# Layer 0's latent attention: four shared score banks, scores and exponentials issued earlier, the convolution in a bank of its own

## The chip, the cores and the metric

The kernel runs on all 8 NeuronCores of one Trainium2 chip. Each core works on its own share of the tokens, with its own copy of the weights and no exchange between cores. The time is that of the slowest core in device microseconds (us), as the median of several runs. A core has TensorE (PE; its weight loads are PEld), VectorE (DVE), ScalarE (ACT), GpSimd (POOL) and SyncE (SP). Every engine works its own instruction list off in order; semaphores tie them together. PE writes only to PSUM, which has eight banks of 128 x 512 float32, ps0 to ps7.

## The reference

Two layers of a trunk, for context tokens and for noisy latent tokens. Layer 0 runs a convolution module and differential attention side by side, then a dense SwiGLU network:

```python
def diff_attention(q, k, v, lam):
    s = einsum('bqhjd,bkhjd->bhjqk', qb, k) * DIFF_SUB_DIM ** -0.5
    p = softmax(s, axis=-1)
    w = p[:, :, 0] - lam * p[:, :, 1]
    return einsum('bhqk,bkhe->bqhe', w, v)

m = silu(cond) @ mod_w + mod_b                 # shift, scale, gate
h = rms_norm(x, norm_g[0]) * (1 + sc1) + sh1
conv_out = silu(layer_norm(depthwise_conv31(a * sigmoid(gt)) + conv_b))
o = rms_norm(diff_attention(q, k_all, v_all, lam), subln_g) * (1 - lam_init)
x = x + g1 * rms_norm(concat(conv_out, o) @ w_out, norm_g[1])
h = rms_norm(x, norm_g[2]) * (1 + sc2) + sh2
x = x + g2 * rms_norm((silu(gate) * up) @ w_down, norm_g[3])
```

## The kernel before

A core holds three groups of 512 tokens: g = 0 and 1 are context, g = 2 is latent. The five engine programs are written out by hand (`pe_program`, `act_program`, `dve_program`, `pool_program`, `sp_program`). Nothing is scheduled by a planner: the order of each engine is the order of the calls. A small class gives every result an event on its engine's counter (`pe_done`, `act_done`, `dve_done`), and a wait asks for a counter's value, so it is met once that engine has got to that place in its list. Python generators (`pull(filler, n)`) slip other work between the blocks of a stage.

The stage in question is the latent attention of layer 0, here called the stage. It has 8 passes, n = 0 to 7 (4 heads times 2 halves of 256 queries). A pass has 5 key tiles times 2 sub-heads, so 10 blocks, and the stage has 80 blocks u = 0 to 79; r = u % 10 is the place in the pass. For each block:

- `s0_scores(v)` (PE, L695) makes the scores of two blocks at once, 2v and 2v+1: a visit. It takes two banks in turn from the pool (0, 1, 2).
- `expo(("SS", u), ("PS", u), PP0, 512)` (ACT, L1016) takes a block's exponential from its bank, which is then free, into one of four SBUF buffers (`PP0`, called P buffers here).
- `s0_out(u)` (PE, L727) multiplies it with the values and adds it up in banks 4 and 5. After it, the block's P buffer is free.

A bank or a buffer is taken in rotation, and whoever takes it waits until its last holder is freed. In iteration u, PE issues the visit for blocks u+2 and u+3 (where u is even), fillers, and `s0_out(u)`; ACT issues the exponential of block u+2 and then its other work of the iteration. The fillers are:

- the convolution taps (PE, L708, bank 3): 31 taps in two passes, 6 of them at r = 0, 2 each at r = 1 to 5 or so; their diagonal weights are made by DVE (L1483);
- ten pieces of layer 1's modulation (PE, L422, 32 small matmuls, bank 6; read by DVE at L1443), at u = 2, 11, 20, 24, 32, 41, 50, 54, 62, 71;
- the norms of groups 0 and 1 (`both`): DVE adds (L1436, L1438) and scales (L1420, L1598), ACT squares (L976) and roots (L983, L987), PE sums in bank 7 (L402);
- the end of the pass before: at r = 0 DVE divides (`heads_apart`, L1502 to L1510), which frees banks 4 and 5 for the next `s0_out`; at r = 3 ACT takes the head's mean square (`head_root`, L1025 to L1029); at r = 4 DVE applies it (`heads_normed`, L1518) and makes a diagonal; at r = 6 PE transposes (`turned`, bank 6); at r = 7 ACT copies out (L1034).

Ahead of the first iteration stands the tail of the output projection of group 1 (`out_b`), whose mean squares are summed in bank 6 and taken by ACT in the first step of `nb` (`pull(nb, 1)`: L983 and L987). The step of `na` does the same for group 0 from bank 7.

Of the kernel before, what the change touches and what calls it, by code (L numbers as in the profile page):

```python
# [106 lines left out]
def pull(filler, n):  # L107

    for _ in range(n):
        next(filler, None)  # L110


def build_program():
# [159 lines left out]
    PS = Rotation([b[:, :] for b in banks])  # L273
# [6 lines left out]
    SS = Rotation([ss_t[:, i, :] for i in range(4)])  # L280
    DIAG = Rotation([diag_t[:, i, :] for i in range(2)])
    PP0 = Rotation([msb[:, 4096 + i * 512:4608 + i * 512] for i in range(4)])
# [92 lines left out]
    ALL = (0, 1, 2, 3, 4, 5, 6, 7)  # L375
    LAT = (0, 1, 7, 6, 4, 5, 2, 3)
    NORM_UNITS = 22
    SHIFT_DVE = (("b", 0, 0), ("b", 0, 1))
    S0_MODS = (2, 11, 20, 24, 32, 41, 50, 54, 62, 71)
    S0_NORMS = [0 if u % 10 in (0, 4, 8, 9) else 1 for u in range(80)]  # L380
# [2 lines left out]
    def pe_program(e):  # L383
# [7 lines left out]
        def bank(key, pool):  # L391
            turn[pool] = turn.get(pool, -1) + 1
            ap, old = PS.take(key, pool[turn[pool] % len(pool)])
            w.wait_ge(*freed(old))
            return ap
# [20 lines left out]
        def mod_piece(l, i, pool):  # L416
            wv = piece(("mod", l, i), 512)
            bk = bank(("mod", l, i), pool)
            w.wait_ge(*ready("sc"))
            for fc in range(4):  # L420
                for k in range(8):
                    m = e.matmul(bk[:, fc * 2:fc * 2 + 2], wv[:, k, fc * 128:(fc + 1) * 128], sc_t[:, 2 * k:2 * k + 2], start=k == 0, stop=k == 7)  # L422
            m.then_inc(*PE_DONE.mark(("used", ("mod", l, i)), ("mod", l, i)))
# [8 lines left out]
        def turned(key, pool):  # L432

            bt = bank((key, "T"), pool)
            w.wait_ge(*ready("tables"))
            w.wait_ge(*ready((key, "o")))
            ob = OB[(key, "o")]
            for qt in range(2):
                m = e.matmul(bt[:, qt * 128:(qt + 1) * 128], ob[:, qt * 128:(qt + 1) * 128], ident_t[:, :], start=True, stop=True)
            m.then_inc(*PE_DONE.mark((key, "T"), ("free", (key, "o"))))  # L440
# [212 lines left out]
        for n in range(8):  # L653
            c, t = n // 2, n % 2
# [29 lines left out]
        def s0_scores(v):  # L684

            n, b = divmod(v, 5)
            h, qh = divmod(n, 2)
            bs = [bank(("SS", 2 * v + j), (0, 1, 2)) for j in range(2)]
            w.wait_ge(*ready(("qS", h, "roped")))
            for t in range(2):  # L690
                kt = 2 * b + t
                w.wait_ge(*ready(("kS", 2 * h + kt // 4, "roped") if kt < 8 else ("ctx", 0)))
                for j in range(2):
                    pr = slice(j * 64, (j + 1) * 64)
                    m = e.matmul(bs[j][:, t * 256:(t + 1) * 256], kS[pr, h, kt * 128:(kt + 1) * 128], qS[pr, h, qh * 256:(qh + 1) * 256], start=True, stop=True)  # L695
                    if t == 1:
                        m.then_inc(*PE_DONE.mark(("SS", 2 * v + j)))

        def s0_taps():
            for c in range(4):  # L700
                bk = bank(("conv", 2, c), (3,))
                w.wait_ge(*ready(("zm", c)))
                for gi in range(4):
                    i = 16 + c * 4 + gi
                    j0, j1 = DGRP[gi]
                    w.wait_ge(*ready(("diag", i)))
                    for j in range(j0, j1):
                        m = e.matmul(bk, DIAG[("diag", i)][:, (j - j0) * 128:(j - j0 + 1) * 128], zS[:, c, j:j + 512], start=j == 0, stop=j == 30)  # L708
                        if j == j1 - 1:
                            m.then_inc(*PE_DONE.mark(("free", ("diag", i)), *([("conv", 2, c)] if gi == 3 else [])))  # L710
                        yield
# [23 lines left out]
        both = chain(na, nb)  # L735
        s0_scores(0)
        pull(out_b, 2)
        pull(na, 1)
        pull(nb, 1)
        for u in range(80):  # L740
            if u % 2 == 0 and u + 2 < 80:
                s0_scores(u // 2 + 1)
            if u in S0_MODS:
                mod_piece(1, S0_MODS.index(u), (6,))
            r = u % 10
            pull(taps, 6 if r == 0 else 2 if r <= 5 and (u // 10) % 2 == 0 else 2 if r <= 4 else 1 if r == 5 else 0)
            pull(both, S0_NORMS[u])
            s0_out(u)
            if r == 6 and u >= 10:
                turned(("O", 2, u // 10 - 1), (6,))  # L750
        pull(both, 2 * NORM_UNITS)
        sums = ln_sums(2, (3, 7))
        pull(sums, 4)
# [215 lines left out]
    def act_program(e):  # L969
# [269 lines left out]
        expo(("SS", 0), ("PS", 0), PP0, 512)  # L1239
        expo(("SS", 1), ("PS", 1), PP0, 512)  # L1240
        pull(out_b, 2)
        pull(na, 1)
        pull(nb, 1)
        for u in range(80):
            n, r = divmod(u, 10)
            if u + 2 < 80:
                expo(("SS", u + 2), ("PS", u + 2), PP0, 512)
            pull(both, S0_NORMS[u])
            if r == 3 and n:
                head_root(("O", 2, n - 1))  # L1250
            if r == 7 and n:
                s0_in(n - 1)
            if r == 6 and n % 2 == 1:
                conv_out(n // 2)
# [953 lines left out]
```

## Time and profile before

| | |
|---|---|
| median of 3 runs | 1324.88 us (1324.28 to 1325.11) |
| the profiled execution, whole | 1323.48 us |
| its span on the slowest core, core 3 | 1321.8 us |
| spans of the 8 cores | 1312.3 to 1321.8 us |
| PE busy over the span | 1161.8 us, 88% |
| ACT busy, DVE busy | 590.4 us, 541.8 us |
| first scores to last output of the stage | 303.9 to 416.5 us |

The times of a trace count from the first instruction of core 3. "Busy" is the time in which an engine works on something; a pause has in brackets how long it was and what ended it. The clock is the share of 2.4 GHz that PE was granted: 1.00 is 2.4 GHz, 0.50 is 1.2 GHz. Ends of matmuls are modelled, so the start of the next piece is the better mark of progress.

### The profile page before, as it was taken

The numbers are of one execution on the slowest core, as the hardware profiler recorded it, in microseconds if no ns is written. First come the engines' busy times: TensorE is split into PE (matmuls) and PEld (weight loads), VectorE is DVE, ScalarE is ACT, GpSimd is POOL, SyncE is SP. The second block draws the span as 40 slices with busy tenths as digits, with TensorE's granted clock in tenths as the row PEclk, the third lists the DMA queues.
The fourth block names the chain that finished last, engine by engine and source line by source line (L and its number), as shares of the span: only waits on it lengthen the run. The fifth ranks groups of instructions, "written<-read, shape, count | busy, mean of one in ns | idle before, by whom it ended". The sixth has DMA issues, their size and how long they took to land.

```text
span 1321.8 us, 21428 instructions; the slowest of 8 cores (1312.3 to 1321.8 us)
## 1 busy us (share of the span) xinstructions
PE 1161.8 (88%) x7570; PEld 581.9 (44%) x7570; DVE 541.8 (41%) x1128; ACT 590.4 (45%) x1135; POOL 94.6 (7%) x178
## 2 busy tenths in 40 slices
PE   1689889898878999999999999767879899999995
PEld 0233444344444444444444444324445455555543
DVE  1225676734665252021356013546774411012248
ACT  2345566356566643211355358455676412211132
POOL 1000001000000000000011011001000000000100
PEclk9689889998799999999999999879879999999998
DMA  9856986546564634352486678625203163335233
GB/s 179 167 158 149 191 150 104 87 65 99 101 105 80 109 58 81 64 96 40 71 138 103 128 136 140 116 49 90 54 1 64 24 100 60 64 64 98 44 69 135
DMA packets 37863, 126.65 MB, mean 96 GB/s; under 512 B 7680, under 2 KB 10880, under 8 KB 31360
## 3 DMA queue, kind: packets, MB, share of 16 engines
q0 software_dynamic: 27104, 103.43, 47.4%
q1 hardware_dynamic: 10656, 21.85, 4.9%
q8 instruction: 64, 1.05, 0.3%
q14 instruction: 39, 0.32, 0.1%
HBM read 217.16 MB, written 11.53 MB: 173 GB/s over the span
## 4 chain that ended last, share of the span: by engine, by line
PE 71%; DVE 10%; ACT 7%; issue 6%; DMA 6%; DVEq 0%; ACTq 0%; SPq 0%; POOLq 0%
PE ps L407 36%; PE ps L506 15%; PE ps L469 5%; PE ps L413 3%; DVE s_tdve L1436 2%; PE ps L402 2%; PE ps L708 2%; DMA s_ring<-modw 2%; PE ps L607 1%; DMA s_x<-xp 1%; DVE s_x L1438 1%; PE ps L422 1%; PE ps L727 1%; ACT s_m L1016 1%; DMA s_gnt<-gn 1%
## 5 line engine op out<-in xcount | busy, mean ns | idle before, releaser
L407 PE MATMUL ps<-s_h,s_ring 128*128 128x512 bf16 (+1 forms) x2736 | 569.8, 367 | 20.1 <-ACT s_h L994 7.3
L407 PEld LDWEIGHTS ps<-s_h,s_ring 128*128 128x128 bf16 x2736 | 267.8, 99 | 305.9 <-issue 40.1
L1610 DVE TENSOR_TENSOR s_r<-s_tact,ps 128x512 bf16<-128x512 f32 (+1 forms) x114 | 72.4, 636 | 363.5 <-PE ps L407 335.9
L506 PE MATMUL ps<-s_r,s_ring 128*128 128x512 bf16 (+1 forms) x912 | 185.4, 358 | 0.5 <-DVE s_m L1610 0.5
L1109 ACT ACTIVATE s_tact<-ps 128x512 f32<-128x512 f32 (+1 forms) x132 | 73.7, 559 | 231.5 <-PE ps L407 231.3
L998 ACT ACTIVATE s_m<-ps 128x512 f32<-128x512 f32 (+2 forms) x128 | 70.5, 551 | 148.8 <-PE ps L506 74.5
L506 PEld LDWEIGHTS ps<-s_r,s_ring 128*128 128x128 bf16 x912 | 89.0, 98 | 89.4 <-issue 1.2
L976 ACT ACTIVATE s_sqr<-s_m 128x512 bf16<-128x512 f32 (+1 forms) x104 | 60.6, 594 | 70.2 <-DVE s_m L1618 63.1
L469 PE MATMUL ps<-s_h,s_ring 128*128 128x512 bf16 (+1 forms) x384 | 86.6, 372 | 5.2 <-ACT s_m L998 3.2
L402 PE MATMUL ps<-s_sqr,s_ones 128*128 128x512 bf16 (+1 forms) x200 | 70.2, 388 | 23.8 <-ACT s_sqr L976 22.7
L1016 ACT ACTIVATE s_m<-ps 128x512 bf16<-128x512 f32 x112 | 61.7, 596 | 50.6 <-PE ps L695 33.4
L1436 DVE SCALAR_TENSOR_TENSOR s_tdve<-s_m,s_mpar,s_rstd 128x512 f32<-128x512 f32 (+1 forms) x96 | 67.3, 701 | 36.4 <-ACT s_rstd L987 36.4
L976 ACT ACTIVATE s_sqr<-s_x 128x512 bf16<-128x512 f32 (+1 forms) x96 | 56.5, 608 | 54.1 <-DVE s_x L1438 37.1
L1420 DVE SCALAR_TENSOR_TENSOR s_tdve<-s_x,s_mpar,s_rstd 128x512 f32<-128x512 f32 (+1 forms) x88 | 60.6, 722 | 31.1 <-ACT s_rstd L987 19.0
L1966 POOL DMA_DIRECT2D s_ring<-w_gu x66 | 34.9, 530 | 444.2 <-PE ps L407 208.1
L1438 DVE TENSOR_TENSOR s_x<-s_x,s_tdve 128x512 f32<-128x512 f32 (+1 forms) x96 | 62.2, 648 | 10.0
L1016 ACT ACTIVATE s_r<-ps 128x512 bf16<-128x512 f32 (+1 forms) x112 | 56.1, 565 | 18.8 <-PE ps L826 17.8
L469 PEld LDWEIGHTS ps<-s_h,s_ring 128*128 128x128 bf16 x384 | 37.3, 101 | 47.8 <-issue 13.3
L1618 DVE TENSOR_TENSOR s_m<-s_m,ps 128x512 f32<-128x512 f32 (+1 forms) x48 | 30.7, 642 | 55.6 <-PE ps L506 54.0
L422 PE MATMUL ps<-s_sc,s_ring 128*128 128x2 bf16 x768 | 23.2, 164 | 33.1 <-DMA s_ring<-modw 18.7
L994 ACT ACTIVATE s_h<-s_tdve,s_mpar 128x512 bf16<-128x512 f32 (+1 forms) x64 | 42.5, 690 | 8.0 <-DVE s_tdve L1420 7.7
L402 PEld LDWEIGHTS ps<-s_sqr,s_ones 128*128 128x128 bf16 x200 | 19.6, 99 | 54.9 <-issue 39.5
(134 smaller groups left out, 1036.4 us busy)
## 6 DMA issues: line engine op xcount, KB each, us to landing
s_ring<-w_gu POOLq DMA_DIRECT2D x66, 512.0 KB, 7.1
s_ring<-modw POOLq DMA_DIRECT2D x24, 1024.0 KB, 10.6
s_ring<-w_down POOLq DMA_DIRECT2D x48, 352.0 KB, 5.7
s_ring<-w_in POOLq DMA_DIRECT2D x10, 1024.0 KB, 10.6
s_ring<-w_out POOLq DMA_DIRECT2D x8, 1024.0 KB, 10.0
s_x<-xp SPq DMA_DIRECT2D x2, 2048.0 KB, 21.3
s_ring<-w_q POOLq DMA_DIRECT2D x4, 1024.0 KB, 10.1
yT<-s_x SPq DMA_DIRECT2D x16, 256.0 KB, 2.0
```

The costliest lines, as they stand in the source:

```text
L402: e.matmul(bk[:, 0:W], ones_t[:, :], SQ[(key, "sq", c)][:, 0:W], start=c == 0, stop=c == 7).then_inc(*PE_DONE.mark(*ev))
L407: m = e.matmul(out, wv[:, k, c0:c0 + 128], h[:, k, s0:s0 + W], start=k == 0, stop=k == 7)
L469: m = e.matmul(bk[:, 0:W], wv[:, k, (c % 4) * 128:(c % 4 + 1) * 128], hT[:, g, k, 0:W], start=k == 0, stop=k == 7)
L506: m = e.matmul(bk[:, 0:W], wv[:, j, :], hid(l, j, g, W), start=j == 0, stop=j == JH - 1)
L976: e.activation(out=buf[:, 0:W], in_=src, func=AF.Square, bias=0.0, scale=1.0).then_inc(*ACT_DONE.mark((key, "sq", c)))
L998: e.activation(out=out, in_=src, func=AF.Copy, bias=0.0, scale=1.0).then_inc(*ACT_DONE.mark(*marks, ("free", ev)))
L1016: e.activation(out=p[:, 0:W], in_=PS[key][:, 0:W], func=AF.Exp, bias=0.0, scale=0.125).then_inc(*ACT_DONE.mark(pkey, ("free", key)))
L1109: e.activation(out=t[:, 0:W], in_=PS[key][:, 0:W], func=AF.Silu, bias=0.0, scale=1.0).then_inc(*ACT_DONE.mark(key + ("silu",), ("free", key)))
L1420: e.scalar_tensor_tensor(t[:, 0:W], x, par(l, n, c, g), RS[(key, "rstd")][:, 0:W], ALU.mult, ALU.mult).then_inc(*DVE_DONE.mark((key, "t", ...
L1436: e.scalar_tensor_tensor(t[:, 0:W], M[:, g, c, 0:W], par(l, 2 if kind == "m" else 5, c, g), RS[(key, "rstd")][:, 0:W], ALU.mult, ALU.mult) ...
L1438: e.tensor_tensor(xT[:, g, c, x0:x0 + W], xT[:, g, c, x0:x0 + W], t[:, 0:W], ALU.add).then_inc(*DVE_DONE.mark(("x", key, c), ("free", (key ...
L1610: e.tensor_tensor(hid(l, j, g, W), TA[ks][:, 0:W], PS[ku][:, 0:W], ALU.mult).then_inc(*DVE_DONE.mark(("hid", l, g, j), ("free", ku), ("fre ...
```

## The change

- Scores, modulation pieces and transposed heads of the stage all take their banks in one rotation from (0, 1, 2, 3). The taps go from bank 3 to bank 6.
- One more visit is issued ahead of the loop, and in iteration u PE issues the visit for blocks u+4 and u+5.
- ACT issues one more exponential ahead of the loop, and in iteration u that of block u+3. The number of P buffers stays four.

```diff
+    S0_BANKS = (0, 1, 2, 3)
...
-            bs = [bank(("SS", 2 * v + j), (0, 1, 2)) for j in range(2)]
+            bs = [bank(("SS", 2 * v + j), S0_BANKS) for j in range(2)]
...
-                bk = bank(("conv", 2, c), (3,))
+                bk = bank(("conv", 2, c), (6,))
...
         s0_scores(0)
         pull(out_b, 2)
+        s0_scores(1)
         pull(na, 1)
         pull(nb, 1)
         for u in range(80):
-            if u % 2 == 0 and u + 2 < 80:
-                s0_scores(u // 2 + 1)
+            if u % 2 == 0 and u + 4 < 80:
+                s0_scores(u // 2 + 2)
             if u in S0_MODS:
-                mod_piece(1, S0_MODS.index(u), (6,))
+                mod_piece(1, S0_MODS.index(u), S0_BANKS)
...
             if r == 6 and u >= 10:
-                turned(("O", 2, u // 10 - 1), (6,))
+                turned(("O", 2, u // 10 - 1), S0_BANKS)
...
         expo(("SS", 1), ("PS", 1), PP0, 512)
         pull(out_b, 2)
+        expo(("SS", 2), ("PS", 2), PP0, 512)
         pull(na, 1)
         pull(nb, 1)
         for u in range(80):
             n, r = divmod(u, 10)
-            if u + 2 < 80:
-                expo(("SS", u + 2), ("PS", u + 2), PP0, 512)
+            if u + 3 < 80:
+                expo(("SS", u + 3), ("PS", u + 3), PP0, 512)
```

In the lists below, line numbers of the changed kernel are one (PE) or two (ACT) higher than before. The first place is ACT's list at the start of the stage: the exponentials of blocks 0 and 1 (ps0, ps1), the end of `out_b`, the two roots of `na` (ps7) and `nb` (ps6), and the next exponentials. Before:

```order
L1016 ACTIVATE s_m<-ps0 128x512 [waits pe_done]
L1016 ACTIVATE s_m<-ps1 128x512 [waits pe_done]
L998 ACTIVATE s_m<-ps3 128x512 [waits pe_done]
L976 ACTIVATE s_sqr<-s_m 128x512 [waits act_done] x2
L983 ACTIVATE s_tact<-ps7 128x512
L987 ACTIVATE s_rstd<-s_tact 128x512 [waits act_done]
L983 ACTIVATE s_tact<-ps6 128x512 [waits pe_done]
L987 ACTIVATE s_rstd<-s_tact 128x512 [waits act_done]
L1016 ACTIVATE s_m<-ps2 128x512 [waits pe_done]
L1016 ACTIVATE s_m<-ps0 128x512 [waits pe_done]
L1016 ACTIVATE s_m<-ps1 128x512 [waits pe_done]
```

Now:

```order
L1018 ACTIVATE s_m<-ps0 128x512 [waits pe_done]
L1018 ACTIVATE s_m<-ps1 128x512 [waits pe_done]
L1000 ACTIVATE s_m<-ps3 128x512 [waits pe_done]
L978 ACTIVATE s_sqr<-s_m 128x512 [waits act_done] x2
L1018 ACTIVATE s_m<-ps2 128x512 [waits pe_done]
L985 ACTIVATE s_tact<-ps7 128x512
L989 ACTIVATE s_rstd<-s_tact 128x512 [waits act_done]
L985 ACTIVATE s_tact<-ps6 128x512
L989 ACTIVATE s_rstd<-s_tact 128x512 [waits act_done]
L1018 ACTIVATE s_m<-ps3 128x512 [waits pe_done]
L1018 ACTIVATE s_m<-ps0 128x512 [waits pe_done]
L1018 ACTIVATE s_m<-ps1 128x512 [waits pe_done]
```

The exponential of block 2 (ps2) now stands ahead of both roots, behind the squares of `out_b`. It needs the scores of visit 1.

The second place is PE's list at the same point: the last sums of `out_b` (ps6), the visit that was in the loop's first iteration, the six taps of u = 0, the first output (ps4, ps5). Before:

```order
L402 MATMUL ps6<-s_sqr,s_ones 128x512 [waits act_done] x3
L695 MATMUL ps2<-s_r1 128x256
L695 MATMUL ps0<-s_r1 128x256
L695 MATMUL ps2<-s_r1 128x256
L695 MATMUL ps0<-s_r1 128x256
L708 MATMUL ps3<-s_r1,s_diag 128x512 x6
L727 MATMUL ps4<-s_r1,s_m 128x129 x2
L727 MATMUL ps5<-s_r1,s_m 128x129 x2
L708 MATMUL ps3<-s_r1,s_diag 128x512 x2
```

Now:

```order
L403 MATMUL ps6<-s_sqr,s_ones 128x512 [waits act_done] x3
L696 MATMUL ps2<-s_r1 128x256
L696 MATMUL ps3<-s_r1 128x256
L696 MATMUL ps2<-s_r1 128x256
L696 MATMUL ps3<-s_r1 128x256
L696 MATMUL ps0<-s_r1 128x256
L696 MATMUL ps1<-s_r1 128x256
L696 MATMUL ps0<-s_r1 128x256
L696 MATMUL ps1<-s_r1 128x256
L709 MATMUL ps6<-s_r1,s_diag 128x512 [waits act_done]
L709 MATMUL ps6<-s_r1,s_diag 128x512 x5
L728 MATMUL ps4<-s_r1,s_m 128x129 x2
```

Two visits stand ahead of the taps instead of one, and the taps wait for ACT, since bank 6 holds the sum that the root of `nb` reads.

The third place is PE's list in iteration u = 2: the visit and the first modulation piece. Before:

```order
L695 MATMUL ps1<-s_r1 128x256 [waits act_done]
L695 MATMUL ps2<-s_r1 128x256
L695 MATMUL ps1<-s_r1 128x256
L695 MATMUL ps2<-s_r1 128x256
L422 MATMUL ps6<-s_sc,s_ring 128x2 [waits weights0_landed]
L422 MATMUL ps6<-s_sc,s_ring 128x2 x31
L708 MATMUL ps3<-s_r1,s_diag 128x512 x2
```

Now:

```order
L696 MATMUL ps2<-s_r1 128x256 [waits act_done]
L696 MATMUL ps3<-s_r1 128x256
L696 MATMUL ps2<-s_r1 128x256
L696 MATMUL ps3<-s_r1 128x256
L423 MATMUL ps0<-s_sc,s_ring 128x2 [waits weights0_landed,act_done]
L423 MATMUL ps0<-s_sc,s_ring 128x2 x31
L709 MATMUL ps6<-s_r1,s_diag 128x512 x2
```

The piece has moved from ps6 to ps0, the bank of block 4, and waits for ACT's exponential of that block.

## Rows read from the trace of the kernel before

**Rows 1.** Windows: stretch, us, busy (count) of each engine, clock, DMA, GB/s.
```profile
366.90:381.40 14.50, 10.78 (x117) 5.97 (x118) 11.94 (x25) 9.99 (x24) 0.53 (x1) 1.00 0.50 88
...
303.90:416.50 112.60, 91.89 (x966) 50.48 (x965) 69.02 (x144) 70.97 (x164) 6.34 (x12) 0.88 0.61 103
```

**Rows 2.** Waits, 300 to 420 us: waiting engine and line, releaser, total us, times, longest.
```profile
PE ps L695 <- ACT s_m L1016: 9.0, 14, 1.7
...
PE ps L727 <- ACT s_m L1016: 5.2, 6, 1.8
...
PE ps L727 <- DVE s_m L1510: 3.8, 2, 2.4
...
ACT s_m L1016 <- PE ps L695: 33.4, 14, 5.2
```

**Rows 3.** Timeline (start, us, work, [idle before]) of PE, start of the stage.
```profile
309.37 0.39 PE L695 MATMUL ps<-s_r 64*128 64x256 bf16 x4
...
309.69 2.09 PE L708 MATMUL ps<-s_r,s_diag 128*128 128x512 bf16 x6
...
313.92 0.95 PE L422 MATMUL ps<-s_sc,s_ring 128*128 128x2 bf16 x32
```

**Rows 4.** Timeline of ACT, start of the stage.
```profile
307.75 1.16 ACT L976 ACTIVATE s_sqr<-s_m 128x512 bf16<-128x512 f32 x2
...
308.79 0.61 ACT L983 ACTIVATE s_tact<-ps 128x512 f32<-128x512 f32 x1
...
310.03 0.58 ACT L983 ACTIVATE s_tact<-ps 128x512 f32<-128x512 f32 x1
```

**Rows 5.** Timeline of DVE, pass 0.
```profile
315.05 0.17 DVE L1443 TENSOR_TENSOR s_mpar<-ps,s_modbt 128x8 f32<-128x8 f32 x1 [3.28 <-PE ps L422]
...
324.56 0.23 DVE L1502 RECIPROCAL s_den<-ps 128x2 f32<-128x2 f32 x2
```

**Rows 6.** Timeline of PE, first taps and outputs of passes 1 and 4.
```profile
323.86 2.59 PE L708 MATMUL ps<-s_r,s_diag 128*128 128x512 bf16 x6
...
326.25 0.64 PE L727 MATMUL ps<-s_r,s_m 128*128 128x129 bf16 x4
...
367.26 1.47 PE L708 MATMUL ps<-s_r,s_diag 128*128 128x512 bf16 x6
```

**Rows 7.** Timeline of ACT, pass 1.
```profile
334.22 0.60 ACT L1016 ACTIVATE s_m<-ps 128x512 bf16<-128x512 f32 x1 [0.41 <-PE ps L402]
```

**Rows 8.** Timeline of ACT, PE and DVE in turn, pass 3.
```profile
357.72 1.09 ACT L1016 ACTIVATE s_m<-ps 128x512 bf16<-128x512 f32 x2 [5.21 <-PE ps L695]
...
359.76 0.20 ACT L1029 ACTIVATE s_ss<-s_ss 128x2 f32<-128x2 f32 x1
...
359.24 0.64 PE L727 MATMUL ps<-s_r,s_m 128*128 128x129 bf16 x4
...
360.21 0.42 DVE L1518 TENSOR_TENSOR s_ob<-s_m,s_ss 128x256 bf16<-128x256 f32 x1
...
367.19 0.23 DVE L1502 RECIPROCAL s_den<-ps 128x2 f32<-128x2 f32 x2
```

**Rows 9.** Timeline of PE, ACT and DVE in turn, pass 5.
```profile
386.48 0.39 PE L695 MATMUL ps<-s_r 64*128 64x256 bf16 x4
...
387.47 0.39 PE L727 MATMUL ps<-s_r,s_m 128*128 128x129 bf16 x4
...
386.97 1.09 ACT L1016 ACTIVATE s_m<-ps 128x512 bf16<-128x512 f32 x2 [4.01 <-PE ps L695]
...
390.54 0.42 DVE L1518 TENSOR_TENSOR s_ob<-s_m,s_ss 128x256 bf16<-128x256 f32 x1 [0.55 <-ACT s_ss L1029]
```

**Rows 10.** Timeline of ACT, PE and DVE in turn, pass 6.
```profile
398.95 1.09 ACT L1016 ACTIVATE s_m<-ps 128x512 bf16<-128x512 f32 x2 [3.24 <-PE ps L695]
...
400.45 0.64 PE L727 MATMUL ps<-s_r,s_m 128*128 128x129 bf16 x4
...
402.08 0.42 DVE L1518 TENSOR_TENSOR s_ob<-s_m,s_ss 128x256 bf16<-128x256 f32 x1
```

## The prediction

> **What bounds the kernel now.** I read the windows first. The stage takes 112.6 us, 303.9 to 416.5. In it PE is busy 91.9 us, ACT 71.0 and DVE 69.0, and the mean clock is 0.88 [rows 1]. So no engine is full, and PE gives away 20.7 us of pauses and about 112.6 x 0.12 = 13.5 us of clock. Outside the stage the change moves nothing; what the stage gains or loses goes through to the end.
>
> The waits say who holds PE up: ACT's exponentials, 9.0 us ahead of scores and 5.2 us ahead of outputs, 14.2 together, and DVE's division 3.8 us. But ACT in turn waits 33.4 us for scores of PE [rows 2]. So ACT is not short of time: the two engines hand each other a buffer, and the hand-over is late. That is what the change goes for.
>
> The timelines say what else stands behind the end of a pass. In pass 0 DVE gets the modulation piece at 315.05 and then works without a pause worth naming until its division starts at 324.56 [rows 5]; PE's first output of pass 1 follows at 326.25 [rows 6]. In pass 3 DVE works from `heads_normed` at 360.21 to the division at 367.19 in the same way [rows 8]. Such a pass ends by DVE, and an exponential that comes sooner buys nothing there. What starts DVE's run decides: the modulation piece that PE makes, or ACT's `head_root`.
>
> **What the change allows.** ACT in iteration u now makes block u+3. The block takes the P buffer of block u-1, one of four, which is freed by output u-1. Before, in an even iteration, the exponential had to wait for the visit that PE issues after that same output u-1. So ACT is let go only one visit sooner, in even iterations; in odd ones it could run on before (the visit made two blocks) and now waits for the output of the even iteration. From PE's side: for the output alone the exponential is one iteration sooner in ACT's list. But the visit at even u takes the banks of blocks u and u+1, so it waits for the exponential of u+1, which ACT issues in iteration u-2: the same place in ACT's list as the exponential of u before. Where a modulation piece or a transposed head has taken one of the four banks within the last four takes, it waits for block u+2, one iteration later than before. The window between the two engines grows at one end and shrinks at the other.
>
> **The sum, part by part.**
>
> (a) The start. The exponential of block 2 stands ahead of both roots in ACT's list and needs visit 1. On PE that visit starts at 309.37 as before [rows 3]. From a visit's start to its exponential it takes 386.97 - 386.48 = 0.49 us [rows 9], so it runs at 309.86. One exponential of a pair takes 0.49 from start to start, so the first root starts at 310.35 where it started at 308.79 [rows 4]: 1.56 late. The root of `nb` then ends at 310.03 + 0.58 + 1.56 = 312.17, and the taps, now in bank 6, start about 0.13 later, at 312.3, where they started at 309.69 [rows 3]: +2.6. Between taps and the first modulation piece lies the same work as before (taps, output, taps, output, a visit), so the piece is 2.6 late, and with it DVE's run of pass 0 and the first output of pass 1. Bounds: if that stretch (4.23 us, 309.69 to 313.92) ran wholly at full clock it would take some 2.5 us and the loss is 0.9; wholly at half clock some 4.8 and 3.2. I take **+2.6**.
>
> (b) The tail of a pass. In the last blocks ACT works on without a pause, and PE follows it. What goes is ACT's short waits for scores, such as 0.41 at 334.22 in pass 1 [rows 7], and about 0.1 per pair. Only passes that don't end by DVE keep this: pass 1, **-0.5**, and pass 7, whose last exponential is one iteration sooner, **-0.3**. Bounds 0 and -2.
>
> (c) `head_root`. In iteration r = 3, ACT issues block r+3 first, which now needs the P buffer of block r = 2, so the output of that iteration. In passes 3 and 6 a modulation piece stands at r = 2 ahead of it, and the clock is at half. Pass 3: the output starts at 359.24 and takes 0.64; about 0.1 later, at 359.98, the exponential may start. Before, it was the second of a pair and started at 357.72 + 0.49 = 358.21: 1.77 late. The last operation of `head_root` then starts at 361.53 instead of 359.76, and DVE's `heads_normed` at 361.7 instead of 360.21 [rows 8]: **+1.5**, which goes through DVE's run to the next pass. Pass 6: output at 400.45, exponential at 401.19 instead of 399.44, 1.75 late; DVE had come to it at 402.08, 0.8 after it was ready, so **+0.9** [rows 10]. Pass 5: output 387.47 with 0.39, exponential at 387.96 instead of 387.46, and DVE already waits 0.55 there [rows 9]: **+0.5**. In passes 1, 2, 4 and 7, other things come later than this. Together +2.9; bounds 0 and +4.
>
> (d) The pieces at r = 0 (u = 20, 50). They take the bank of block u+2 and wait for its exponential ahead of the six taps, where bank 6 was free. ACT is one exponential off there, at most 0.5 each; most of it passes while PE issues the visit. **+0.2**, bounds 0 and +1.
>
> (e) The clock. PE's small waits for outputs in the tail of a pass gather into one longer pause before the next visit, since outputs no longer wait but visits do. After the longer pauses PE ran at half: six taps took 2.39 us from start to next start at 323.86, and 1.34 at 367.26 after the short ones [rows 6]. The pass that starts there is the one with clock 1.00 [rows 1]. If it starts at half clock now, it loses 1.1 on the taps, most of it behind DVE, and 0.3 to 0.5 on the modulation piece behind it. **+0.5** for this pass and the same for the longer half stretch at the start: +1.0, bounds -3 and +4.
>
> Sum: 2.6 - 0.8 + 2.9 + 0.2 + 1.0 = **+5.9 us**. Made against the profiled execution: 1323.5 + 5.9 = 1329.4. The median of the runs lies 1.4 above that execution, so I put the time at 1324.9 + 5.9 = **1330.8 us**.
>
> **The rivals.** *Faster: the waits simply go.* With a lead of one more block PE never waits for an exponential. For it: 14.2 us of such waits, and 33.4 us in which ACT stood idle [rows 2]. Passes 0 and 3 end by DVE and would keep theirs; if the other six of eight lose their share it is 14.2 x 6/8 = 10.7 us, 1314. Against it: the P buffers let ACT go hardly sooner, as worked out above. It decides if PE's wait ahead of the scores of r = 8 and r = 0 falls under 0.2 us each. The Trainium skill speaks for this one: "Perfetto Trace Analysis", Optimization Strategy, says that the same gap coming back through a stretch can mean that too few PSUM or SBUF buffers are there for the next tile. The gaps do come back here, and by that rule a fourth score bank would take the 14.2 us; the rows let me follow it for banks, but the buffer that binds by my reading is the one in SBUF, of which there are as many as before.
>
> *No change.* Term (a) is real but small, because PE runs its first stretch at full clock (+0.9), and (c) costs only in pass 3 (+1.5), while the tails give 1 to 2 us back: 1324.9 + 1 = 1326.
>
> *Slower still, by the clock.* Each pass now begins behind one long pause instead of several short ones, and runs at half clock for longer. If four passes lose one more microsecond, the time is 1330.8 + 4 = 1335. The rows of pass 4 at clock 1.00 against the stage's 0.88 show that such a state is at stake [rows 1].
>
> *It doesn't do what it says.* The lists show the order changed as said. But "two visits ahead" holds only until a modulation piece or a transposed head takes a bank of the rotation; that is in the sum, in (c) and (d).
>
> **How the numbers follow.** My forecast, +2.7 to +10 (1327.5 to 1335), gets 0.55; slower still 0.1; no change, within 2.6 us (0.2%, about what a measurement of this kernel can tell from no change), 0.2; faster 0.15, centred on 1314. Range: the bounds of the terms add to +0.9 - 2 - 3 = -4 and +3.2 + 4 + 1 + 4 = +12. The lower end takes in the case of no change and reaches 1321; the upper is put at 1336. Left out are the faster case and the far end of the clock. Faster 0.15, same 0.2, slower 0.65.
>
> **What would show it.** (a) Taps of u = 0 start 2 to 3 us after the first visits' end, behind a wait for ACT's root, and DVE's first modulation read is as late. (c) In passes 3 and 6 an exponential waits for an output (a wait of ACT for PE at the output's line, which the profile before doesn't have), and `heads_normed` follows the root. (b) ACT's waits for scores go down, but its waits for PE in all don't. (e) A clock of the stage below 0.88. I am wrong if PE's wait for exponentials falls by more than half and passes 1, 2 and 5 shorten, or if the taps start before 311.

## The result, and the profile after

Median of four runs 1335.41 us (1333.19 to 1336.26), against 1324.99 us (1324.28 to 1325.36) for the kernel before. The ratio is 1.0076, 95% interval 1.0063 to 1.0089. The change makes the kernel **slower, by 10.4 us**; the prediction was 1330.8, +5.9. The last kernel below was timed three times against the kernel before; in the first two comparisons most executions were slowed by a disturbance of one die, so that only the third has a ratio.

The profiled execution after the change took 1336.26 us, with a span of 1334.7 (core 7 is the slowest). The window of the stage (start shifted with the first visit), in the columns of [rows 1]:

```profile
306.50:425.60 119.10, 94.22 (x966) 51.52 (x965) 69.22 (x144) 71.76 (x163) 6.34 (x12) 0.84 0.57 98
```

PE, DVE and ACT do the same work as in [rows 1], and the stretch is 119.1 us instead of 112.6. PE's busy time rose by 2.3 us all the same (91.9 to 94.2), as the clock went from 0.88 to 0.84. The waits in it, in the columns of [rows 2] (waiting engine and line, releaser, total us, times, longest):

```profile
ACT s_m L1018 <- PE ps L728: 38.1, 25, 3.8
...
DVE s_mpar L1446 <- PE ps L423: 28.3, 10, 7.6
...
PE ps L696 <- ACT s_m L1018: 15.1, 15, 2.8
DVE s_ob L1521 <- ACT s_ss L1031: 9.5, 6, 3.5
...
PE ps L728 <- DVE s_m L1513: 4.8, 3, 2.3
...
PE ps L709 <- ACT s_tact L985: 2.3, 1, 2.3
...
ACT s_m L1018 <- PE ps L696: 0.9, 1, 0.9
```

Against [rows 2] the totals of these waits are nearly the same and have changed places. PE waited 9.0 + 5.2 = 14.2 us for exponentials, and now waits 15.1, all of it ahead of scores. ACT waited 33.4 us for scores and now waits 0.9 for scores and 38.1 for outputs (L728), that is for a P buffer. A fourth bank removed one limit and showed the other that stood right behind it. PE's wait of 2.3 us ahead of the taps (L709) is new.

Where the time went can be followed from the first visit on. The table has means over the eight cores, from the trace of each kernel; "growth" is the later arrival after the change.

| event, us from the first visit | before | after | growth |
|---|---|---|---|
| first taps | 6.02 | 8.41 | +2.39 |
| first output of pass 1 | 22.21 | 25.48 | +3.27 |
| first output of pass 2 | 37.89 | 40.34 | +2.45 |
| first output of pass 3 | 50.45 | 53.01 | +2.56 |
| `heads_normed`, pass 3 | 54.64 | 58.98 | +4.34 |
| first output of pass 4 | 63.02 | 68.16 | +5.14 |
| first output of pass 5 | 79.44 | 84.76 | +5.32 |
| `heads_normed`, pass 5 | 84.92 | 90.97 | +6.05 |
| first output of pass 6 | 91.72 | 97.77 | +6.05 |
| first output of pass 7 | 102.84 | 109.37 | +6.53 |
| first sum of the layer norm behind the stage | 111.51 | 117.70 | +6.19 |
| from there to the end | 903.94 | 907.12 | +3.18 |

The stage thus gave +6.2 us, and the rest of the program +3.2. The first visit itself stood 2.1 us later (302.1 and 304.2), ahead of every moved instruction; the kernel before, run again, had it at 303.0, so I do not count that as the change's.

The rows that answer to [rows 3], [rows 6] and [rows 9], timeline of PE, core 7 (start, us, work, what it waited for):

```profile
311.96 0.61 PE L696 MATMUL ps<-s_r 64*128 64x256 bf16 x8
...
314.88 2.72 PE L709 MATMUL ps<-s_r,s_diag 128*128 128x512 bf16 x6 [2.31 <-ACT s_tact L985]
...
319.80 0.95 PE L423 MATMUL ps<-s_sc,s_ring 128*128 128x2 bf16 x32
...
329.41 0.39 PE L696 MATMUL ps<-s_r 64*128 64x256 bf16 x4 [2.81 <-ACT s_m L1018]
...
364.80 0.64 PE L728 MATMUL ps<-s_r,s_m 128*128 128x129 bf16 x4
...
372.26 0.40 PE L696 MATMUL ps<-s_r 64*128 64x256 bf16 x4 [2.65 <-ACT s_m L1018]
...
373.96 2.40 PE L709 MATMUL ps<-s_r,s_diag 128*128 128x512 bf16 x6
...
376.15 0.64 PE L728 MATMUL ps<-s_r,s_m 128*128 128x129 bf16 x4
```

The taps wait 2.31 us for ACT's root. At 329.41 and 372.26 stands the pause that all of a tail's short waits became: one visit waits 2.8 and 2.65 us. Behind the second, the six taps of pass 4 take 376.15 - 373.96 = 2.19 us, where they took 1.34 before [rows 6]: that pass now starts at the lower clock level, 1.2 GHz.

ACT and DVE in passes 0, 3, 5 and 6, same core, which answer to [rows 4], [rows 5] and [rows 8 to 10]:

```profile
312.45 0.60 ACT L1018 ACTIVATE s_m<-ps 128x512 bf16<-128x512 f32 x1 [0.94 <-PE ps L696]
...
312.94 0.59 ACT L985 ACTIVATE s_tact<-ps 128x512 f32<-128x512 f32 x1
...
314.16 0.58 ACT L985 ACTIVATE s_tact<-ps 128x512 f32<-128x512 f32 x1
...
365.53 0.60 ACT L1018 ACTIVATE s_m<-ps 128x512 bf16<-128x512 f32 x1 [2.20 <-PE ps L728]
...
367.09 0.20 ACT L1031 ACTIVATE s_ss<-s_ss 128x2 f32<-128x2 f32 x1
...
396.54 0.60 ACT L1018 ACTIVATE s_m<-ps 128x512 bf16<-128x512 f32 x1 [0.71 <-PE ps L728]
...
410.24 0.60 ACT L1018 ACTIVATE s_m<-ps 128x512 bf16<-128x512 f32 x1 [1.94 <-PE ps L728]
```

```profile
320.93 0.17 DVE L1446 TENSOR_TENSOR s_mpar<-ps,s_modbt 128x8 f32<-128x8 f32 x1 [5.02 <-PE ps L423]
...
330.44 0.23 DVE L1505 RECIPROCAL s_den<-ps 128x2 f32<-128x2 f32 x2
...
367.40 0.43 DVE L1521 TENSOR_TENSOR s_ob<-s_m,s_ss 128x256 bf16<-128x256 f32 x1 [1.55 <-ACT s_ss L1031]
...
374.39 0.23 DVE L1505 RECIPROCAL s_den<-ps 128x2 f32<-128x2 f32 x2
...
399.62 0.43 DVE L1521 TENSOR_TENSOR s_ob<-s_m,s_ss 128x256 bf16<-128x256 f32 x1 [1.04 <-ACT s_ss L1031]
...
412.11 0.42 DVE L1521 TENSOR_TENSOR s_ob<-s_m,s_ss 128x256 bf16<-128x256 f32 x1 [0.89 <-ACT s_ss L1031]
```

In pass 3 the output starts at 364.80, the exponential behind it at 365.53, the last operation of `head_root` at 367.09, and `heads_normed` at 367.40, each released by the one before. From there to the division DVE takes 374.39 - 367.40 = 6.99 us, as it took 6.98 before [rows 8]. So the delay goes through to pass 4 whole.

### The profile page after: what moved, and what is told of

It reads as the page before. It is cut to its first block, busy times and chain, and to the rows that moved or that the text cites. A ratio compares the mean times of both kernels' runs of the same rounds, so it can differ in the third digit from the quotient of the medians.

```text
span 1334.7 us, 21394 instructions; the slowest of 8 cores (1323.5 to 1334.7 us)
## 1 busy us (share of the span) xinstructions
PE 1169.2 (88%) x7570; PEld 584.0 (44%) x7570; DVE 542.0 (41%) x1128; ACT 591.9 (44%) x1135; POOL 94.6 (7%) x178
## 4 chain that ended last, share of the span: by engine, by line
PE 73%; DVE 10%; ACT 6%; issue 5%; DMA 5%; DVEq 0%; ACTq 0%; POOL 0%; POOLq 0%
PE ps L408 39%; PE ps L507 15%; PE ps L470 5%; PE ps L414 3%; DMA s_ring<-w_in 2%; DVE s_tdve L1439 2%; PE ps L403 2%; PE ps L709 2%; DMA s_ring<-modw 2%; PE ps L608 2%; DVE s_x L1441 1%; PE ps L423 1%; ACT s_m L1018 1%; PE ps L728 1%; DMA s_ring<-w_q 1%
## 5 line engine op out<-in xcount | busy, mean ns | idle before, releaser
L1018 ACT ACTIVATE s_m<-ps 128x512 bf16<-128x512 f32 x112 | 62.6, 594 | 55.2 <-PE ps L728 38.1
L978 ACT ACTIVATE s_sqr<-s_x 128x512 bf16<-128x512 f32 (+1 forms) x96 | 56.5, 608 | 54.9 <-DVE s_x L1441 38.1
L709 PE MATMUL ps<-s_r,s_diag 128*128 128x512 bf16 x124 | 44.9, 473 | 2.3 <-ACT s_tact L985 2.3
## 6 DMA issues: line engine op xcount, KB each, us to landing
s_ring<-modw POOLq DMA_DIRECT2D x24, 1024.0 KB, 10.7
s_ring<-w_q POOLq DMA_DIRECT2D x4, 1024.0 KB, 10.4
```

Of the source, the lines that this page charges most:

```text
L978: e.activation(out=buf[:, 0:W], in_=src, func=AF.Square, bias=0.0, scale=1.0).then_inc(*ACT_DONE.mark((key, "sq", c)))
L1018: e.activation(out=p[:, 0:W], in_=PS[key][:, 0:W], func=AF.Exp, bias=0.0, scale=0.125).then_inc(*ACT_DONE.mark(pkey, ("free", key)))
```

## The experiments

In every kernel "stage" is the time from the first visit to the first sum of the layer norm behind it, mean over the eight cores of one profiled execution. "Half-clock time" is the time within it in which PE was granted 0.50 of its clock. All columns but the ratio are in us, and `heads_normed` counts from the first visit. The kernel before had 111.5 and, run again without an edit, 111.2. The comparison of runs is the ratio to the kernel before on the same chip. The two don't agree to a microsecond: the stage and the rest of the program together put six P buffers 4.3 us above the kernel before and ACT's half alone 15.8, where the ratios say 1.5 and 10.7. The cores of one execution differ too, by up to 5 us (with `head_root` first the stage took 112.1 to 117.0), so a few tenths between two kernels say nothing. The stages tell where a loss sits, and the ratios how large it is.

| kernel | ratio (95% interval) | stage | half-clock time in it | `heads_normed`, pass 3 |
|---|---|---|---|---|
| before | | 111.5 | 23.0 | 54.6 |
| the change | 1.0076 (1.0063 to 1.0089) | 117.7 | 31.1 | 59.0 |
| roots first | 1.0039 (1.0020 to 1.0057) | 115.2 | 27.7 | 56.2 |
| six P buffers | 1.0011 (0.9997 to 1.0026) | 114.2 | 29.0 | 56.6 |
| `head_root` first | 1.0009 (0.9994 to 1.0023) | 114.0 | 28.2 | 57.2 |
| roots first, six P buffers | 1.0009 (0.9998 to 1.0020) | 110.4 | 24.3 | 54.1 |
| PE's half alone | 1.0045 (1.0028 to 1.0063) | 119.3 | 31.1 | 56.7 |
| ACT's half alone | 1.0081 (1.0062 to 1.0101) | 123.2 | 34.6 | 60.3 |
| conv bank alone | 1.0017 (1.0003 to 1.0030) | 114.1 | 27.3 | 57.0 |
| before, DVE reads late | 0.9946 (0.9926 to 0.9966) | 105.1 | 10.2 | 48.9 |
| the same, `head_root` first | 0.9934 (0.9919 to 0.9949) | 99.7 | 7.3 | 47.9 |

By the ratios the first three edits of the change gave back more than their expectations said: 4.9 us where 1.4 to 2.4 were expected, 8.6 where about 3 were, and 8.9 where I had expected 3 in the stage. They also don't add: roots first and six P buffers together gave 8.9, no more than either of the other two alone. In the stage they do add, roughly: 2.5 and 3.5 alone, 7.3 together. A part of the difference lies behind the stage, where the change lost 3.2 us that these kernels lost only in part; it is followed up below.

**Roots first.** The change, with ACT's early exponential behind the two roots: only term (a) is touched.

```
         pull(out_b, 2)
-        expo(("SS", 2), ("PS", 2), PP0, 512)
         pull(na, 1)
         pull(nb, 1)
+        expo(("SS", 2), ("PS", 2), PP0, 512)
```

> The changed kernel with one move: in ACT's list the exponential of block 2 stands behind the two roots at the start of the stage, where it was. My theory: taps of u = 0 start about 1.6 us sooner than in the change, the first modulation piece and DVE's run of pass 0 with them, and all of it reaches the end: 1333.0 to 1334.0 us against 1335.4. Rival (the late start is hidden behind DVE's work of pass 0): no gain, 1335.4.

The stage fell by 2.5 us, to 115.2. PE's timeline there (core 1) has what is left of the wait:

```profile
313.46 0.61 PE L696 MATMUL ps<-s_r 64*128 64x256 bf16 x8
...
314.85 2.72 PE L709 MATMUL ps<-s_r,s_diag 128*128 128x512 bf16 x6 [0.78 <-ACT s_tact L985]
```

0.78 us instead of 2.31: the exponential ahead of the roots cost the first 1.5 us, as worked out in (a), and the rest of the wait is bank 6, which waits for the last root where bank 3 did not. The taps start 1.6 us sooner in the mean of the cores, as expected; the rest of the 2.5 us came later in the stage.

**Six P buffers.** The change, with two more buffers (free space in the same tile) in the rotation that the stage uses.

```
+    PPS = Rotation([msb[:, 4096 + i * 512:4608 + i * 512] for i in range(4)] + [msb[:, 7168 + i * 512:7680 + i * 512] for i in range(2)])
...
-                expo(("SS", u + 3), ("PS", u + 3), PP0, 512)
+                expo(("SS", u + 3), ("PS", u + 3), PPS, 512)
```

> The changed kernel with six P buffers instead of four (the two more lie where the swapped keys and queries were, which are done by then). My theory: ACT no longer waits for outputs; head_root of passes 3, 5 and 6 comes back to its place, worth about 3 us: 1332 to 1333 us, with waits of ACT for outputs near zero. Rival (four buffers are enough; the loss comes from the banks that modulation pieces and transposed heads take out of the rotation, and from the clock): within 0.7 us of 1335.4.

The stage fell by 3.5 us. The waits (core 0):

```profile
ACT s_m L1019 <- PE ps L697: 28.8, 12, 5.1
...
PE ps L697 <- ACT s_m L1019: 11.9, 13, 3.0
```

ACT's waits for outputs (L729 here) are gone from the list, so the P buffers were indeed what held ACT. But ACT waits for scores again, 28.8 us, and PE still waits 11.9 us for exponentials. ACT really is three blocks ahead here, and it gains next to nothing by it.

**`head_root` first.** The change with its four P buffers; in iteration r = 3 ACT issues `head_root` ahead of the exponential. If the lead as such were what the P buffers deny, this would bring nothing; if term (c) is the price, it brings as much as the six buffers.

```
+            if r == 3 and n:
+                head_root(("O", 2, n - 1))
             if u + 3 < 80:
                 expo(("SS", u + 3), ("PS", u + 3), PP0, 512)
-            if r == 3 and n:
-                head_root(("O", 2, n - 1))
```

> The changed kernel with one move: in iteration r = 3 of a pass ACT issues head_root ahead of the exponential, not behind it; four P buffers as in the change. It tells the late head_root apart from everything else that the P buffers do. My theory: heads_normed of passes 3, 5 and 6 comes back by 1.6, 0.5 and 0.9 us, so the stage (first scores to first sum of the layer norm) takes 114.7 us, 3 less than the change's 117.7. Rival (six buffers helped by letting ACT run ahead in general): 116.5 us or more.

The stage fell by 3.7 us, to 114.0, and ACT (core 0) waits for outputs as before:

```profile
ACT s_m L1018 <- PE ps L728: 35.9, 25, 3.8
```

With the waits taken away by buffers the stage was 114.2, with the waits left and only `head_root` moved 114.0. The places agree. Between the first output of pass 3 and its `heads_normed` the change had lost 1.8 us against the kernel before; with `head_root` first it lost nothing there, and with six buffers 0.1. So what the 36 us of waits cost was, in the main, the one `head_root` that stood behind them. Moving `head_root` in the kernel before, by itself, was not tried, so it isn't shown that all of the 3.7 us is a loss undone; a part may be a gain that the move brings anywhere.

**Roots first and six P buffers** together, which undoes (a) in part and (c), and leaves the fourth bank, the lead and the taps in bank 6.

> The changed kernel with six P buffers and with the exponential of block 2 behind the roots. My theory: the two gains add, as one is in pass 0 and the other in passes 3 to 6: the stage takes 117.7 - 3.5 - 2.5 = 111.7 us, the same as before the change (111.5), so that the wider lead by itself is worth nothing. Rival (with both costs gone the lead pays at last): 109 us or less and faster than before.

The stage is 110.4, 1.1 us shorter than before, and the ratio, 1.0009, is not told from 1. So the fourth bank, the deeper lead and the taps' bank together are worth about 1 us in the stage and nothing at the end. The taps' bank alone cost 2.6 us of the stage (below). If the two simply add, the bank and the lead are worth some 3.7 us in the stage, an estimate from these two kernels; at the end the ratios, 1.0009 and 1.0017, leave less than 1 us for them, within their intervals. A kernel with the lead and without the taps' wait was not tried. The waits (core 3) show that the two engines still wait for each other.

```profile
ACT s_m L1019 <- PE ps L697: 24.3, 10, 4.5
...
PE ps L697 <- ACT s_m L1019: 10.8, 13, 3.0
```

**PE's half alone.** The change with ACT again two blocks ahead: PE's visits are early and on four banks.

```
-        expo(("SS", 2), ("PS", 2), PP0, 512)
...
-            if u + 3 < 80:
-                expo(("SS", u + 3), ("PS", u + 3), PP0, 512)
+            if u + 2 < 80:
+                expo(("SS", u + 2), ("PS", u + 2), PP0, 512)
```

> The changed kernel with PE's side alone: four banks, scores two visits ahead, taps in bank 6; ACT issues its exponentials two blocks ahead, as before the change. My theory (the P buffers and the places in ACT's list set the window, not the banks): the delay of head_root in iteration r = 3 is gone, the taps of u = 0 wait only for the root where it stood (about 1 us late instead of 2.6), but each visit now waits for an exponential one iteration later in ACT's list; 1327 to 1331 us, so slower than before (1325.0) and faster than the change (1335.4). Rival, too few banks: the fourth bank is what helps, 1318 to 1322.

**ACT's half alone.** The kernel before with the same three lines of ACT turned the other way (an exponential of block 2 ahead, u + 3 in the loop).

> The kernel before with ACT's side alone: exponentials three blocks ahead, one ahead of both roots; three banks, scores one visit ahead and taps in bank 3 as before. My theory: taps of u = 0 start on time, as bank 3 is free, but in iteration r = 3 the exponential ahead of head_root now waits for the visit of r = 4, later than in the change, so heads_normed comes 2 to 4 us later in passes 2, 3, 5 and 6: 1331 to 1336 us. Rival (PE is held by exponentials alone, and any lead of ACT helps): under 1325.

The waits for exponentials of PE in the first (core 0), and of ACT for scores in the second (core 1):

```profile
PE ps L696 <- ACT s_m L1018: 17.6, 15, 3.7
...
PE ps L423 <- ACT s_m L1018: 2.0, 1, 2.0
```

```profile
ACT s_m L1016 <- PE ps L695: 47.1, 19, 5.4
```

Either half alone makes the engine that was sent ahead wait more for the one that was not: PE 17.6 us against 9.0 ahead of scores, and ACT 47.1 against 33.4 [rows 2]. Both stages are longer than with the whole change (119.3 and 123.2 against 117.7). By the ratio PE's half alone costs less than the change, 1.0045 against 1.0076, though its stage is the longer one; I read no more into that than that it lies between the kernel before and the change, as expected. With ACT's half alone `heads_normed` of pass 3 is 5.7 us later than before, where I had expected 2 to 4, and the ratio is at the upper end of what I expected.

**The convolution's bank alone.** The kernel before, with the taps in bank 6 and the pieces and transposed heads in bank 3.

```
-                bk = bank(("conv", 2, c), (3,))
+                bk = bank(("conv", 2, c), (6,))
...
-                mod_piece(1, S0_MODS.index(u), (6,))
+                mod_piece(1, S0_MODS.index(u), (3,))
...
-                turned(("O", 2, u // 10 - 1), (6,))
+                turned(("O", 2, u // 10 - 1), (3,))
```

> The kernel before with only the banks of the taps and of the modulation pieces and transposed heads exchanged: taps in bank 6, the others in bank 3. It measures by itself what the taps' wait for the root of nb costs. My theory: taps of u = 0 start 0.8 to 1.1 us later, the stage takes about 112.4 us against 111.5, within 0.2% of before. Rival (no cost, DVE is the later one anyway): 111.5 us.

The stage grew by 2.6 us, not 0.9, and the ratio has 2.2 us of it. PE's timeline (core 7):

```profile
311.75 0.61 PE L695 MATMUL ps<-s_r 64*128 64x256 bf16 x4
312.99 2.72 PE L708 MATMUL ps<-s_r,s_diag 128*128 128x512 bf16 x6 [0.62 <-ACT s_tact L983]
```

The taps wait 0.62 us here (0.56 to 0.99 over the cores), and then the group takes 2.72 us, on every core. In the kernel before it took 2.09 on the core of [rows 3], but 1.47 on two cores and 2.60 to 2.65 on the other five, 2.27 in the mean: some cores were at half clock there already. By `heads_normed` of pass 1 the delay is 1.3 us, by that of pass 2 1.7 and of pass 3 2.3; the half-clock time of the stage is 4.3 us up. My expectation had counted the wait and not the clock behind it. The split inside (a) holds: of its 2.6 us, 1.56 were the early exponential and the other 40% the bank, and measured the bank is 1.3 of 3.2 us at `heads_normed` of pass 1, also 40%.

**DVE reads late.** If the scores and exponentials were not what ends a pass, what is? [rows 5] begins with DVE's wait for a modulation piece. In the whole stage of the kernel before (core 3) those waits are:

```profile
DVE s_mpar L1443 <- PE ps L422: 25.5, 10, 6.8
...
DVE s_ob L1518 <- ACT s_ss L1029: 10.7, 5, 4.5
```

DVE has 69.0 us of work in 112.6 and stands 25.5 us in front of ten pieces that nobody needs at once, while norms and head work that are ready are queued behind. What is late on DVE is then late on ACT and on PE. In the tail of pass 0 ACT's square waits for DVE's add, the exponential stands behind the square in ACT's list, and PE's output waits for that exponential (core 3):

```profile
320.82 0.63 ACT L976 ACTIVATE s_sqr<-s_x 128x512 bf16<-128x512 f32 x1 [1.44 <-DVE s_x L1438]
...
322.08 0.39 PE L727 MATMUL ps<-s_r,s_m 128*128 128x129 bf16 x4 [1.78 <-ACT s_m L1016]
```

The edit, to the kernel before, moves the read three iterations later (one where it is at r = 4) and behind the norms of its iteration:

```
+    S0_READS = tuple(u + (1 if u % 10 == 4 else 3) for u in S0_MODS)
...
-            if u in S0_MODS:
-                mod_piece(1, S0_MODS.index(u))
-                if S0_MODS.index(u) == 3:
-                    mod_end(1, 0)
+            pull(both, S0_NORMS[u])
+            if u in S0_READS:
+                mod_piece(1, S0_READS.index(u))
+                if S0_READS.index(u) == 3:
+                    mod_end(1, 0)
-            pull(both, S0_NORMS[u])
```

> The kernel before with one move on DVE: it reads each modulation piece of the stage three iterations later (one later for the pieces at r = 4), behind the norms of that iteration; banks, scores and exponentials as before. If a pass ends by DVE, whose run starts when PE has made the piece, then DVE's 25 us of waits for pieces shrink and passes 0, 3 and 4 get shorter: the stage takes 106 to 109 us against 111.5, the time 1320 to 1323 where before is 1325.1. Rival (DVE's run is not what ends these passes, ACT's exponentials are): 111.5 us and no gain.

```profile
DVE s_ob L1519 <- ACT s_ss L1030: 25.9, 8, 7.7
...
DVE s_mpar L1444 <- PE ps L423: 2.0, 2, 1.3
```

The wait for pieces fell from 25.5 to 2.0 us (core 2), the stage from 111.5 to 105.1, its half-clock time from 23.0 to 10.2, and the kernel to 0.9946 of its time: faster than both, and by somewhat more than I had expected. No bank, no buffer and no lead was touched. What DVE waits for now is ACT's root, 25.9 us, and that names the next edit.

**DVE reads late, `head_root` first.** As above, plus the edit of ACT at r = 3, on top of the kernel before.

> As the late read of the modulation pieces in the kernel before, and besides ACT issues head_root ahead of the exponential in iteration r = 3. With pieces out of DVE's way, heads_normed waits for head_root; it comes half a microsecond sooner in seven passes, of which I expect three or four to pass it on: 1 to 2 us less than the late read alone. Rival (the exponential that is pushed back costs PE as much): the same as the late read alone.

> The same kernel as the late read with head_root first, a third time, as the comparison beside the kernel before gave no ratio yet. From the stage of its first trace (99.6 us against 111.5 before and 105.1 for the late read alone), less about 1 us of later half-clock stretches, I expect a ratio of 0.990 to 0.994. Rival (the gain of the stage doesn't reach the end of the slowest core): 0.9946 as the late read alone, or more.

The ratio is 0.9934 (1314.82 us against 1324.35), inside what I expected of the third comparison. The stage is 99.7 us, in the first 99.6. The rows of the third, core 3:

```profile
DVE s_ob L1519 <- ACT s_ss L1030: 19.0, 8, 4.5
...
PE ps L696 <- ACT s_m L1017: 6.9, 12, 1.7
PE ps L728 <- ACT s_m L1017: 2.6, 6, 0.8
DVE s_mpar L1444 <- PE ps L423: 2.0, 2, 1.3
```

I had expected 1 to 2 us of this step in the stage and it gave 5.4. Even PE's waits for exponentials, which the change had aimed at, are 9.5 us here against 14.2, with three banks and a lead of two. At the end most of it isn't seen: the intervals of 0.9946 and 0.9934 overlap, and the rest of the program took 906.1 us after the stage instead of 904.9. That is the fastest kernel of this study, about 8.7 us (1324.35 x 0.0066) under the kernel before.

## Why the prediction was right, and where it was wrong

**Direction and mechanism: right; the size was in part luck.** Slower was given 0.65, and 1335.4 lies inside the range, which ended at 1336. But it lies above the band of my forecast proper, 1327.5 to 1335, and 0.6 us under the top of the range, and 3.2 us of it came from where the forecast had nothing. The central argument, that ACT is let go by the P buffer and not by the bank, stands in the profile after as 33.4 us of waits for scores that became 38.1 us of waits for outputs. The six-buffer kernel shows it from the other side.

**(a) The start, +2.6.** Taps +2.59 on the core of the rows (5.76 to 8.35 from the first visit), +2.39 in the mean. But the modulation piece was 3.3 us late on that core and the first output of pass 1 3.2 (mean +3.27), outside the bounds of 0.9 to 3.2 by a hair: the start ran wholly at half clock (0.51 from 314.8 to 319.8 on core 7), the upper end that I had named and not taken. Mis-sized by 0.6.

**(b) The tails, -0.5 and -0.3.** Pass 1: from +3.27 to +2.45 is -0.8. Pass 7: from +6.53 to +6.19 is -0.3. Right in place, slightly small.

**(c) `head_root` late, +1.5, +0.5, +0.9.** In the mean: pass 3 from +2.56 to +4.34, +1.8; pass 5 from +5.32 to +6.05, +0.7; pass 6 from +6.05 to +6.52, +0.5. Together 3.0 for a forecast of 2.9. That it is this mechanism is borne out by moving `head_root` alone: the growth at all three places is gone, and 3.7 us of the stage came back (the half clock behind it included).

**(d) Pieces at r = 0, +0.2.** Pass 2 moved by +0.1 in all and pass 5 by less than could be told from (c). Too small to read apart.

**(e) The clock, +1.0, and "Outside the stage the change moves nothing; what the stage gains or loses goes through to the end": this is the step that failed.** Inside the stage the clock cost somewhat more than was said: pass 4 starts at the lower level, and between `heads_normed` of pass 3 and the first output of pass 4 the delay grew by 0.8 us, where 0.5 was forecast; the start lost the 0.6 of (a). The stage came out at +6.2 for a forecast of +5.9. The other 3.2 us came behind it, where not an instruction had moved. 1.7 of them are in one place. PE of core 3, before and then after, at the same line:

```profile
671.36 0.59 PE L402 MATMUL ps<-s_sqr,s_ones 128*128 128x512 bf16 x2
674.15 0.59 PE L402 MATMUL ps<-s_sqr,s_ones 128*128 128x512 bf16 x2 [2.20 <-ACT s_sqr L976]
674.58 1.89 PE L407 MATMUL ps<-s_h,s_ring 128*128 128x512 bf16 x8
```

```profile
679.06 0.59 PE L403 MATMUL ps<-s_sqr,s_ones 128*128 128x512 bf16 x2
...
681.86 0.92 PE L403 MATMUL ps<-s_sqr,s_ones 128*128 128x512 bf16 x2 [2.20 <-ACT s_sqr L978]
682.57 3.29 PE L408 MATMUL ps<-s_h,s_ring 128*128 128x512 bf16 x8
```

and the windows of 7 us around it, before and after (clock third from the right):

```profile
672.00:679.00 7.00, 4.85 (x23) 2.28 (x24) 1.66 (x3) 3.64 (x6) 0.53 (x1) 1.00 0.86 150
```

```profile
679.70:686.70 7.00, 4.84 (x15) 1.93 (x16) 1.63 (x3) 3.15 (x5) 0.29 (x1) 0.76 0.73 143
```

The pause ahead is 2.20 us in both. Behind it PE of the kernel before goes on at 2.4 GHz and PE of the changed one at 1.2: the stretch around the pause, from the eight matmuls ahead of it to the end of the eight behind it, is 6.68 us long before and 8.37 after, and the same 8 matmuls take 3.29 us where they took 1.89. It is one or the other, core by core: all eight cores of the kernel before have 6.68, and again all eight when it was run again; all eight of the change have 8.37. Of the edited kernels some have 6.68 on every core (six P buffers, the convolution's bank), others about 8.3 on two or three cores (roots first on three, `head_root` first on two), so that their means lie between 6.68 and 7.31. The change was profiled once; that all its cores pay may be a matter of that execution. The loss belongs to no moved instruction. Another 1 us comes in the first 36 us behind the stage, in the gate and up matmuls, where every core's clock was 0.95 and had been 1.00. Half-clock time in the stage rose by 8.1 us (23.0 to 31.1) and behind it by 7.9 (69.4 to 77.3). What decides whether the same pause is followed by full or by half clock was not tried and stays open. The last 1 us between 6.2 + 3.2 and the 10.4 of the medians I can't place; one execution's mean core against the slowest cores of several is no finer than that.

**The rivals.** *Faster* asked for waits under 0.2 us ahead of the scores of the passes' ends; there are 2.65 and 2.8 us. Nor do more P buffers make it true: with six of them and the roots first, though with the taps still in bank 6, the ratio was 1.0009. The rule of the Trainium skill that I had put beside it ("Perfetto Trace Analysis", Optimization Strategy: a gap that keeps coming back can mean too few PSUM or SBUF buffers) does not fit here: with a bank and two buffers more, PE's gaps went from 14.2 to 10.8 us and the time did not move. The same section of the Trainium skill also tells the reader to find what a gap waits for and to make that start sooner; the late reads are that, and took 7 us off. *No change* was low on (a), 0.9 where 3.3 was measured, and on (c), 1.5 where it was 3.0. *Slower still, by the clock* gave 1335, and on the number alone it is the nearest; but it put the microseconds into four passes, and only pass 4 lost one so.

## What to carry to other kernels

Before you give one engine more lead, write down every resource that the leading instruction takes, and which one is freed last; a bank more does nothing when the SBUF buffer comes free with the same output. Then look for what stands behind the leading instruction in the same in-order list, here `head_root` and the roots of the start: 36 us of ACT's waits could stay at no price that was seen, once the root no longer stood behind one of them. And where two engines wait for each other all along a stage, ask what a third one is standing in front of: here 25.5 us of DVE in front of data that it didn't need yet.

## What the runs showed of the hardware that I had not expected

- The same pause of 2.20 us, with the same work on both sides, was followed by full clock on all eight cores of one kernel and by half clock on all eight of another, 1.7 us apart; in other kernels it went both ways among the cores of one execution. The kernels differ in their instructions only between 300 and 420 us, and the pause stands at about 675.
- A wait of 0.56 to 0.99 us, where there had been none, came with a stage longer by 2.6 us: the six taps behind it took 2.72 us instead of 2.27 in the mean of the cores, and the half-clock time of the stage rose by 4.3 us.
- It works the other way too. Taking away DVE's wait shortened the stage by 6.4 us and its half-clock time by 12.8 us, 23.0 to 10.2, with the same matmuls. How much of what the edit gave is clock isn't shown.
